# Attention heads' halves after the softmax, and one Strassen product of the last block a cycle earlier

## What was changed

1. Attention: `heads_hi` on ScalarE goes behind `exps`, `heads_lo` on VectorE behind `masked` and `normalised`.
2. The second shared product, P6, of the last block of both Strassen stages is computed one cycle earlier, between P4 and P3 of the block before it. The last cycle is then P7, P2, P4, P3. The last block's snapshot after P6 goes to a buffer of its own (`snap_last`), and the sums that P7 and P4 read are made in the cycle before.
3. In P6, P7 and P4 of every block the narrow multiplications (low weights by high activations, 256 columns) come first and the wide ones (512 columns) after them.
4. The instructions of the last cycle on ScalarE and VectorE are written out in a new order.

```diff
     if b + 1 == blocks:
-        return [("P6", b), ("P2", b), ("P7", b), ("P4", b), ("P3", b)]
-    return [("P2", b), ("P6", b), ("P1", b + 1), ("P7", b), ("Q5", b + 1), ("P4", b), ("P3", b)]
+        return [("P7", b), ("P2", b), ("P4", b), ("P3", b)]
+    ahead = [("P6", b + 1)] if b + 2 == blocks else []
+    return [("P2", b), ("P6", b), ("P1", b + 1), ("P7", b), ("Q5", b + 1), ("P4", b)] + ahead + [("P3", b)]
...
+        mix_snap = rbc[:, :].rearrange("p (a n) -> p a n", a=2)
+        ffn_snap = ybuf[:, 0, :].rearrange("p (a n) -> p a n", a=2)
...
-                for half in range(2):
-                    ... wide half: 4 multiplications
-                for half in range(2):
-                    ... narrow half: 4 multiplications
-                    mm.then_inc(st.used, 1)
+                on_last = "wide" if name in ("P6", "P7", "P4") else "narrow"
+                if on_last == "wide":
+                    narrow()
+                    wide()      # each half ends in mm.then_inc(st.used, 1)
+                else:
+                    wide()
+                    narrow()    # as before
...
-                        if 0 <= slot - 13 < UNITS:
-                            heads_hi(slot - 13)
                         if 0 <= slot - 9 < UNITS:
                             exps(slot - 9)
+                        if 0 <= slot - 13 < UNITS:
+                            heads_hi(slot - 13)
...
                 act.wait_ge(st.used, st.number("P6", b) + 2)
+                if b + 1 == st.blocks:
+                    nc.scalar.activation(st.snap_last, st.reg_a[b % 2], ACT.Copy).then_inc(st.cb, 1)
+                    return
...
+            block_hi(ffn, "P7", BLOCKS - 1)
+            gate_second(ffn, BLOCKS - 2)
+            block_hi(ffn, "P2", BLOCKS - 1)
+            copy_p1_p6(ffn, BLOCKS - 1)
+            block_hi(ffn, "P4", BLOCKS - 1)
+            block_hi(ffn, "P3", BLOCKS - 1)
+            silu(BLOCKS - 2)
+            copy_p1_p6_p7(ffn, BLOCKS - 1)
...
-                        if 0 <= slot - 13 < UNITS:
-                            heads_lo(slot - 13)
                         if 0 <= slot - 9 < UNITS:
                             masked(slot - 9)
                         if 0 <= slot - 10 < UNITS:
                             normalised(slot - 10)
+                        if 0 <= slot - 13 < UNITS:
+                            heads_lo(slot - 13)
...
                     block_lo(ffn, name, n)
+                    if name == "P6" and n > b:
+                        sum_x3(ffn, n)
+                        sum_x4(ffn, n)
+                        continue
...
+            block_lo(ffn, "P7", BLOCKS - 1)
+            block_lo(ffn, "P2", BLOCKS - 1)
+            gate_joined(ffn, BLOCKS - 2)
+            gate_scaled(BLOCKS - 2)
+            block_lo(ffn, "P4", BLOCKS - 1)
+            up_first(ffn, BLOCKS - 2)
+            block_lo(ffn, "P3", BLOCKS - 1)
+            up_joined(ffn, BLOCKS - 2)
+            up_scaled(BLOCKS - 2)
+            up_second(ffn, BLOCKS - 1)
+            hidden_out(BLOCKS - 2)
+            gate_first(ffn, BLOCKS - 1)
```

More of the change, by code:

```diff
@@ L125 @@
     first_slot: int
+    snap_last: object
     last_group: int
@@ L404, in build @@
                       sem("up_first_half_out"), sem("up_second_half_out"), sem("up_joined")]
-        mix = Stage(0, KT, 4, G_OPROJ + 7, *regions(A, B), m_both,
+        mix = Stage(0, KT, 4, mix_snap, G_OPROJ + 7, *regions(A, B), m_both,
                     *mix_slots, *block_sems)
-        ffn = Stage(KT, BLOCKS, 0, G_U0, *regions(B, A), s_both,
+        ffn = Stage(KT, BLOCKS, 0, ffn_snap, G_U0, *regions(B, A), s_both,
                     *ffn_slots, *block_sems)
@@ L900, in product, with wide @@
-                for half in range(2):
[L901 to L905, removed]
-                    mm.then_inc(st.used, 1)
+                def wide():
+                    for half in range(2):
+                        if st is ffn and b == 0 and name == "P1":
+                            pe.wait_ge(s_pl, (KP - 1, KT - 1)[half])
+                        pe.wait_ge(st.hi, n + half + 1)
+                        for q in range(4):
+                            both, _ = operand(st, name, 4 * half + q)
+                            mm = pe.matmul(r, st.slot_hi[st.slot(n + half)][:, q, :], both, start=(not on and half == 0 and q == 0),
+                                           stop=(on_last == "wide" and half == 1 and q == 3), skip_group_check=on)
+                        if on_last == "wide":
+                            mm.then_inc(st.used, 1)
@@ new lines, in narrow @@
+                def narrow():
+                    for half in range(2):
+                        pe.wait_ge(st.lo, n + half + 1)
+                        for q in range(4):
+                            _, u_h = operand(st, name, 4 * half + q)
+                            mm = pe.matmul(r[:, 1, :], st.slot_lo[st.slot(n + half)][:, q, :], u_h, start=False,
+                                           stop=(on_last == "narrow" and half == 1 and q == 3), skip_group_check=on)
+                        if on_last == "narrow":
+                            mm.then_inc(st.used, 1)
@@ L1176, in _ @@
                     else:
+                        if 0 <= slot - 9 < UNITS:
+                            exps(slot - 9)
                         if 0 <= slot - 13 < UNITS:
                             heads_hi(slot - 13)
-                        if 0 <= slot - 9 < UNITS:
-                            exps(slot - 9)
             def conv_hi(j):
@@ L1318, in _ @@
                 combination3_hi(c)
-            for b in range(KT):
+            for b in range(KT - 1):
                 for name, n in cycle_products(b, KT):
                     block_hi(mix, name, n)
-                    if name == "P6":
+                    if name == "P6" and n == b:
                         if b == 0:
@@ L1336, in _ @@
                             attention_gate(b - 1)
-                    if b and name == ("Q5" if b + 1 < KT else "P7"):
+                    if b and name == "Q5":
                         conv_gate(b - 1)
@@ L1340, in _ @@
                         copy_p1_p6_p7(mix, b)
-                        if b + 1 < KT:
-                            copy_p1(mix, b + 1)
+                        copy_p1(mix, b + 1)
+            block_hi(mix, "P7", KT - 1)
+            gate_second(mix, KT - 2)
+            block_hi(mix, "P2", KT - 1)
+            copy_p1_p6(mix, KT - 1)
+            attention_gate(KT - 2)
+            block_hi(mix, "P4", KT - 1)
+            block_hi(mix, "P3", KT - 1)
+            conv_gate(KT - 2)
+            copy_p1_p6_p7(mix, KT - 1)
             for k in range(SPL):
@@ L1510, in _ @@
             second_tokens(KT - 1)
-            for b in range(BLOCKS):
+            for b in range(BLOCKS - 1):
                 for name, n in cycle_products(b, BLOCKS):
@@ L1515, in _ @@
                         copy_p1(ffn, 0)
-                    if name == "P6" and b:
+                    if name == "P6" and b and n == b:
                         gate_second(ffn, b - 1)
@@ L1519, in _ @@
                         copy_p1_p6(ffn, b)
-                    if b and name == ("Q5" if b + 1 < BLOCKS else "P7"):
+                    if b and name == "Q5":
                         silu(b - 1)
@@ L1523, in _ @@
                         copy_p1_p6_p7(ffn, b)
-                        if b + 1 < BLOCKS:
-                            copy_p1(ffn, b + 1)
+                        copy_p1(ffn, b + 1)
+            block_hi(ffn, "P7", BLOCKS - 1)
[6 more added lines that the diff above has]
+            copy_p1_p6_p7(ffn, BLOCKS - 1)
             for k in range(SPL):
@@ L1915, in up_first @@
                 dve.wait_ge(st.cb, st.base + b + 1)
-                nc.vector.tensor_tensor(up_t[:, b % 2, :, 0:TH], st.reg_c[b % 2], snap_b[:, :, :], ALU.subtract).then_inc(st.u1, 1)
+                snap = st.snap_last if b + 1 == st.blocks else snap_b[:, :, :]
+                nc.vector.tensor_tensor(up_t[:, b % 2, :, 0:TH], st.reg_c[b % 2], snap, ALU.subtract).then_inc(st.u1, 1)
             def up_joined(st, b):
@@ L1977, in _ @@
             sum_x2(mix, 0)
-            for b in range(KT):
+            for b in range(KT - 1):
                 for name, n in cycle_products(b, KT):
                     block_lo(mix, name, n)
+                    if name == "P6" and n > b:
+                        sum_x3(mix, n)
+                        sum_x4(mix, n)
+                        continue
                     if name == "P2" and b:
@@ L1994, in _ @@
                             gate_joined(mix, b - 1)
-                    if b and name == ("P1" if b + 1 < KT else "P7"):
+                    if b and name == "P1":
                         up_joined(mix, b - 1)
@@ L2009, in _ @@
                         up_second(mix, b)
+            block_lo(mix, "P7", KT - 1)
+            block_lo(mix, "P2", KT - 1)
+            gate_joined(mix, KT - 2)
+            block_lo(mix, "P4", KT - 1)
```

(13 more changed lines are left out.)

## What the kernel has to compute

```python
n = rms_norm(h, g_mix)
z = n @ w_in                         # q, k, v | cb, cc, ch | ga, gc
# branch A: windowed attention with sinks, 16 heads of 64, 4 blocks of 128 queries
s = einsum(q, k) * scale; m = max(max(s), sink); p = exp(s - m)
w = p / (sum(p) + exp(sink - m)); o = einsum(w, v)
# branch B: gated short convolution
y = conv3(cc * ch) * cb
merged = sigmoid(ga) * (o @ w_attn_o) + sigmoid(gc) * (y @ w_conv_o)
h = h + merged @ w_out
h = h + memory_cross_attention(rms_norm(h, g_xattn), rms_norm(mem, g_mem))
gu = rms_norm(h, g_ffn) @ w_gate_up; h = h + (silu(g) * u) @ w_down
return rms_norm(h, g_final)
```

## The kernel as it stood

| | before |
|---|---|
| time, median of 3 | 2660.78 us |
| profiled execution | 2660.86 us, span 2659.1 us |
| PE busy | 2632.4 us (99%) |
| DVE busy | 1844.8 us (69%) |
| ACT busy | 1212.2 us (46%) |
| granted TensorE clock, mean | 0.997 |
| chain that ended last | PE 96%, DVE 3%, issue 1%, ACT 1% |

### One profiled run, no edit

One profiled execution on the slowest core, in us unless ns is written; L12 is line 12 of the kernel. 1 busy time (PEld: TensorE's weight loads), 2 busy tenths in 40 slices (PEclk: granted clock), 3 DMA queues, 4 the chain that ended last, 5 costly groups with the idle time before them and its releaser, 6 DMA issues.

```text
span 2659.1 us, 35396 instructions
## 1 busy us (share of the span) xinstructions
PE 2632.4 (99%) x13393; PEld 2244.0 (84%) x13393; DVE 1844.8 (69%) x3147; ACT 1212.2 (46%) x2259; POOL 55.8 (2%) x106
## 2 busy tenths in 40 slices
PE   8999999999999999999999999999999999999998
PEld 7888888888888888888888888888888888888887
DVE  3557876755999964457889999999999973234334
ACT  4334553444555543345655555555555542223221
POOL 0000000000000000000000000000000000000000
PEclk9999999999999999999999999999999999999999
DMA  4332222545445473233444343443434463343222
GB/s 168 95 89 85 74 80 84 193 143 173 132 144 162 131 266 116 98 104 120 150 117 133 115 135 108 125 126 115 135 108 124 126 218 131 129 139 124 95 98 92
DMA packets 329757, 338.98 MB, mean 127 GB/s; under 512 B 11292, under 2 KB 240756, under 8 KB 327028
## 3 DMA queue, kind: packets, MB, share of 16 engines
q1 hardware_dynamic: 318580, 288.48, 35.4%
q0 software_dynamic: 11008, 48.24, 4.6%
HBM read 299.98 MB, written 36.70 MB: 127 GB/s over the span
## 4 chain that ended last, share of the span: by engine, by line
PE 96%; DVE 3%; issue 1%; ACT 1%; DMA 0%; DVEq 0%; ACTq 0%
PE bank L898 27%; PE bank L680 15%; PE bank L681 15%; PE bank L682 15%; PE bank L904 14%; PE bank L695 2%; PE bank L696 2%; PE bank L697 2%; PE bank L788 0%; DVE y_out L2350 0%; PE bank L999 0%; PE bank L971 0%; DVE pt_lo L1706 0%; DVE h_both L1613 0%; ACT w_hi L1078 0%
## 5 line engine op out<-in xcount | busy, mean ns | idle before, releaser
L1588 DVE TENSOR_TENSOR w_lo<-raw,w_hi 128x512 fp32r<-128x512 f32 x352 | 243.5, 692 | 477.4 <-ACT w_hi L1078 476.5
L1078 ACT ACTIVATE w_hi<-raw 128x512 fp32r<-128x512 f32 x352 | 222.2, 631 | 583.4 <-PE bank L682 580.1
L680 PE MATMUL bank<-h_both,w_hi 128*128 128x512 f32 x864 | 340.9, 395 | 0.0
L681 PE MATMUL bank<-h_both,w_hi 128*128 128x512 f32 x864 | 336.8, 390 | 0.0
L682 PE MATMUL bank<-h_both,w_lo 128*128 128x512 f32 x864 | 336.6, 390 | 0.0
L1590 DVE SCALAR_TENSOR_TENSOR w_lo<-raw,par,w_hi 128x512 fp32r<-128x512 f32 x192 | 143.7, 750 | 170.4 <-ACT w_hi L1078 169.4
L1853 DVE TENSOR_TENSOR w_lo<-braw,w_hi 128x512 fp32r<-128x512 f32 x392 | 251.0, 683 | 9.1 <-ACT w_hi L1248 9.1
L1248 ACT ACTIVATE w_hi<-braw 128x512 fp32r<-128x512 f32 x392 | 222.4, 625 | 39.8 <-PE bank L904 23.9
L1078 ACT ACTIVATE w_hi<-raw,par 128x512 fp32r<-128x512 f32 x192 | 138.3, 724 | 213.7 <-PE bank L682 126.9
L682 PEld LDWEIGHTS bank<-h_both,w_lo 128*128 128x128 f32 x864 | 162.2, 188 | 34.8
L680 PEld LDWEIGHTS bank<-h_both,w_hi 128*128 128x128 f32 x864 | 162.2, 188 | 32.1 <-issue 0.2
(11 more groups left out here) (285 smaller groups left out, 5348.4 us busy)
## 6 DMA issues: line engine op xcount, KB each, us to landing
braw<-in_w_gate_up_dram SPq DMA_DIRECT2D x160, 512.0 KB, 5.2
raw<-in_w_down_dram SPq DMA_DIRECT2D x88, 512.0 KB, 3.7
raw<-in_w_in_dram SPq DMA_DIRECT2D x72, 512.0 KB, 3.7
braw<-in_w_in_dram SPq DMA_DIRECT2D x64, 512.0 KB, 5.1
raw<-in_w_out_dram SPq DMA_DIRECT2D x32, 512.0 KB, 3.7
hidden_spilled<-up_t POOLq DMA_DIRECT2D x44, 256.0 KB, 5.8
raw<-in_w_attn_o_dram SPq DMA_DIRECT2D x16, 512.0 KB, 3.7
raw<-in_w_conv_o_dram SPq DMA_DIRECT2D x16, 512.0 KB, 3.7
```

The lines of the kernel that those rows point to most:

```text
L680: pe.matmul(o_, w_hi[:, s, c], hi, start=(k == 0), stop=False)
L681: pe.matmul(o_, w_hi[:, s, c], lo, start=False, stop=False)
L1078: nc.scalar.activation(w_hi[:, s, :], raw[:, n % RAW, (b0 + k) % 2, :], ACT.Copy, scale=sc).then_inc(s_hi, 1)
L1588: nc.vector.tensor_tensor(w_lo[:, s, :], src, w_hi[:, s, :], ALU.subtract).then_inc(s_lo, 1)
```

## On the chip

Run time stayed within half a per cent, down by 0.25%.

| | before | after |
|---|---|---|
| time, median of 11 runs each | 2660.99 us (2660.21 to 2662.76) | 2654.56 us (2653.23 to 2656.40) |
| ratio, with 95% interval | | 0.9975 (0.9968 to 0.9983) |
| profiled span | 2659.1 us | 2652.7 us |

The change makes the kernel 6.4 us faster, a ratio of 0.9975.

A forecast was written before the change was run, and what follows sets the result against it. TensorE was taken to bound the kernel, busy for 2632.4 of 2659.1 us. Stage ends 4.9 us less and attention 2.5 us more made it 2.4 us faster: 2658.4 us, between 2655.2 and 2661.0.

The forecast's parts named there:

- All four gaps at the stage ends close, minus 4.9 us: End of each Strassen stage: with P6 a cycle earlier, P7 and P4 no longer wait for snapshots, 4.9 us less.
- the extra sums fit into the cycle before: Cycle before the last: the two sums and the split moved there fit, since VectorE stood idle for 3.71 us.
- The new attention order costs 2.5 us: Attention steps with taps: VectorE waits for exponentials and ScalarE's split, some 0.7 us in each of four steps, plus 2.5 us.
- Putting narrow multiplications ahead of wide ones leaves their number and length as they are: no term: Order inside P6, P7 and P4: narrow multiplications first change neither number nor length, so no effect on the time.

## Looking back

### Why the prediction was wrong

The measured gain of 6.4 us is the sum of three parts: closing the gaps at the ends of the two Strassen stages brings 5.2 us, the new order of narrow and wide multiplications brings 3.3 us, and the new order in the attention costs 2.3 us. Together that is 6.2 us, and the profiled span fell by 6.4 us. The forecast, 2.4 us faster, had the first part at 4.9, the last at 2.5 and the middle one at nothing: of the 4.0 us that it missed, the middle one is 3.3.

- **All four gaps at the stage ends close, minus 4.9 us: right.** With the stage ends changed alone, the two stages took 1094.69 us in place of 1099.87, 5.2 us less, and no wait for a snapshot was left. The wait rows (3.1 and 1.8 us) leave out a little: by the starts of the multiplications the four gaps cost 1.26, 0.95, 1.99 and 0.95 us, of which 0.10 us each is that the second multiplication behind the gap starts 335 ns after the first, not 233. The forecast that the extra sums fit into the cycle before held too; no new wait opened.
- **The new attention order costs 2.5 us: right.** With that order alone, TensorE's waits for `pt_lo` rose from 3.3 to 5.6 us and the attention took 2.3 us longer, while its time was 1.2 us above (interval 1.3 us faster to 4.0 us slower). Taking it out of the changed kernel gave 2.43 us back in the trace. The mechanism is the one foretold: VectorE's split waits for a split on ScalarE that is now queued behind the exponentials, 0.67 us in the step at 265 us. In the whole attention VectorE waits so in 28 of 32 units, 14.4 us in all. Only at four transposes, in and just behind the steps in which VectorE also has the taps to do, does it reach TensorE; elsewhere VectorE idled before anyway. The change moved both splits at once, and no run moved one of them alone.
- **"Putting narrow multiplications ahead of wide ones leaves their number and length as they are: no term": wrong, and this step took the forecast out of its range.** With only that order changed, a full cycle of seven products fell from 19.553 to 19.493 us. Over the 56 blocks that is 3.3 us, the same as the stages of the whole change have over those with the stage ends changed alone (1091.37 and 1094.69 us). The step took the length of a multiplication as a property of its shape. In the trace it depends on what ran before it. Distances between the starts of the multiplications, as means over the 250 runs of eight in the trace of the kernel before between 1400 and 2100 us: the wide ones (512 columns) behind a run of narrow ones (256 columns) start 233, 236, 228, 233 and 231 ns apart and from then on 227 ns; the narrow ones start 113 and 119 ns apart and from then on 120 ns. The first five distances between wide ones together lose 27 ns, the first two between narrow ones gain 7: about 20 ns for each change from narrow to wide. The cycle before had seven such changes. With P6, P7 and P4 turned round, like meets like at six of the seven borders between products, and four changes from narrow to wide are left: 3 x 20 ns = 60 ns, the 19.553 less 19.493 us that were measured. It is the change of form and not the border between two products that costs: in the changed kernel, where the wide ones of two products follow each other, the distance across the border is 227 ns, and 120 ns where narrow ones do.

Here are 16 wide and 16 narrow multiplications by their weight loads in the two traces, both full of work. Before, from 1700.95 us, two products and the start of the next (start, length; PEld, eight loads in each row):

```profile
1700.95 1.70 PEld L898 LDWEIGHTS bank<-s_both,w_hi 128*128 128x128 f32 x8
1702.69 1.13 PEld L904 LDWEIGHTS bank<-s_both,w_lo 128*128 128x128 f32 x8
1703.75 1.70 PEld L898 LDWEIGHTS bank<-s_both,h_both 128*128 128x128 f32 x8
1705.48 1.13 PEld L904 LDWEIGHTS bank<-s_both,h_both 128*128 128x128 f32 x8
1706.54 1.70 PEld L898 LDWEIGHTS bank<-h_both 128*128 128x128 f32 x8
```

After, from 1700.09 us, the wide half of one product, a whole one and the narrow half of the next:

```profile
1700.09 1.70 PEld L905 LDWEIGHTS bank<-s_both,w_hi 128*128 128x128 f32 x8
1701.83 1.77 PEld L905 LDWEIGHTS bank<-s_both,h_both 128*128 128x128 f32 x8
1703.64 1.13 PEld L916 LDWEIGHTS bank<-s_both,h_both 128*128 128x128 f32 x8
1704.70 1.03 PEld L916 LDWEIGHTS bank<-h_both 128*128 128x128 f32 x8
1705.66 1.70 PEld L905 LDWEIGHTS bank<-h_both 128*128 128x128 f32 x8
```

From the first start shown to the last, as many loads of each kind take 5.59 us before, with two changes from narrow to wide, and 5.57 us after, with one. No engine is waited for in either, so no wait row and no row of the chain of waits shows the difference; only the distance between starts does.

Three runs bound the reason. With twice the changes (every product in four runs of four) a cycle took 19.647 us: slower in the direction foretold, at 13 ns for each added change and not 20, since a run of four is over before the five long distances are. With a fourth product turned round, which leaves the number of changes at four, the cycle stayed at 19.493 us, so it isn't the earlier release of a slot nor the place of the narrow ones. Without the attention's new order the cycle stayed at 19.493 us too. What inside TensorE makes the first wide multiplications behind narrow ones slower was not found: the traces show their distances and not the cause. The narrow ones also differ from the wide ones in reading low weights and in writing half of the sums, and no run separates this from the number of columns.

The Trainium skill, page "TensorE: Matmul & The Clock Gate", section "Wait — 56ns, not 53.3ns?", gives a start-to-start distance of columns / 2.4 GHz + about 2.5 ns at full clock, 215.7 ns for 512 columns. Taken for every multiplication here, it would make the order neutral, as the prediction had it. This case differs, in the size as well: 227 ns at best and up to 236 ns behind a narrow run, in streams that load new weights for every multiplication, and the measurement decides.

One thing adds to the value of the gaps. With only the order changed and the gap left in, one execution shows TensorE idle for 1.74 us at the end of the ffn stage and then a granted clock of 0.50 for 3.4 us, in which eight wide multiplications took 3.02 us in place of 2.00; the stage lost 1.6 us there. The kernel with the gaps closed has no wait there. How often the kernel before falls into it isn't known: its trace, and that of the kernel with only the attention changed, have the same gap at full clock. Nor did the clock fall at the new waits of the attention, up to 1.44 us long.

### What to carry to other kernels

Where one engine is busy for 99% of the span, look not only at its waits but at the distance between starts inside full stretches: two forms of multiplication that alternate can cost more than the same ones in longer runs, and turning every other group round so that like meets like opened no new wait here. When a consumer on one engine is moved behind other work, ask where its producer on the other engine goes too: two moves together made VectorE wait 0.3 to 0.7 us in 28 of 32 units here, which cost TensorE 2.3 us in four of them. A change made of parts is worth taking apart, since one part of this one cost 2.3 us of the 8.5 us that the others brought.

### What the runs showed of the hardware

- Wide multiplications (512 columns) behind a run of narrow ones (256 columns) start 228 to 236 ns apart for the first five distances, 227 ns after that; narrow ones behind a wide run start 113 and 119 ns apart, then 120 ns.
- After 3.5 us of idle time at the end of the kernel, TensorE ran the same eight small products at 352 ns each in the traces of some kernels (clock 0.5) and at 250 ns each in those of others (clock 1.0), though the code there is the same in all. That moves the last stretch by about 1 us, a sixth of the whole effect studied here.
